# First mixer of a two-block transformer kernel: where the attention's pairs of heads stand among the slots of the recurrence

## The edit

The start slots of the pairs become a table: 16 starts over slots 0 to 38, so the last pair's product with v stands in slot 42. The product with v moves from ahead of the slot's projections to behind them. The parts of the output projection move from eight slots between 36 and 49 to slots 43 to 50, one in each. In slot 0 ScalarE's part of the modulation sum moves ahead of the first pair's exponentials. VectorE's loop gets one more slot, in which it adds the last part to the residual. Without the file's head, the whole diff:

```diff
@@ -226,7 +226,13 @@
 
 
 UNITS, PER_ROUND, SLOTS = 32, 8, 51
-CAT_SLOT, PARTS = 35, (36, 37, 38, 40, 42, 45, 48, 49)
+CAT_SLOT, PARTS = 42, (43, 44, 45, 46, 47, 48, 49, 50)
+PAIR_SLOTS = (0, 3, 6, 8, 11, 14, 16, 19, 22, 24, 27, 30, 32, 34, 36, 38)
+
+
+def pair_at(slot, lag):
+
+    return [p for p in range(len(PAIR_SLOTS)) if PAIR_SLOTS[p] == slot - lag]
 
 
 def heads_at(slot):
@@ -1156,10 +1162,8 @@
                 ins.then_inc(att_o, 1)
 
             for slot in range(SLOTS):
-                if slot < UNITS and slot % 2 == 0:
-                    pair_scores(slot // 2)
-                if 4 <= slot < UNITS + 4 and slot % 2 == 0:
-                    pair_out(slot // 2 - 2)
+                for p in pair_at(slot, 0):
+                    pair_scores(p)
                 recurrence(slot, False)
                 if slot >= UNITS + 3:
                     recurrence(slot, True)
@@ -1177,8 +1181,11 @@
                 if slot == 1:
                     mod_turn()
                     pe.wait_ge(mod_c, 3)
-                if 2 <= slot < UNITS + 2:
-                    pair_transposed(slot // 2 - 1, slot % 2)
+                for p in pair_at(slot, 4):
+                    pair_out(p)
+                for v in range(2):
+                    for p in pair_at(slot, 2 + v):
+                        pair_transposed(p, v)
                 if slot < UNITS + 3:
                     recurrence(slot, True)
                 if slot == PARTS[0]:
@@ -1966,8 +1973,9 @@
 
             for slot in range(SLOTS):
                 raw_inputs(slot)
-                if slot < UNITS and slot % 2 == 0:
-                    p = slot // 2
+                if slot == 0:
+                    mod_sum()
+                for p in pair_at(slot, 0):
                     w, c = P * (2 if p < 8 else 4), 2 * (p % 4)
                     act.wait_ge(att_m, p + 1)
                     for v in range(2):
@@ -1976,21 +1984,19 @@
                                              accum_out=st[:, 16 + c + v:17 + c + v])
                     act.wait_ge(att_x, p + 1)
                     nc.scalar.activation(st[:, 24 + c:26 + c], st[:, 48 + c:50 + c], ACT.Exp).then_inc(att_p, 1)
-                if 4 <= slot < UNITS + 4 and slot % 2 == 0:
-                    i, j = divmod(slot // 2 - 2, 4)
-                    act.wait_ge(att_o, slot // 2 - 1)
+                for p in pair_at(slot, 4):
+                    i, j = divmod(p, 4)
+                    act.wait_ge(att_o, p + 1)
                     nc.scalar.activation(e_oT[:, j, P * i:P * (i + 1)], mx[:, 3, 0:P], ACT.Copy).then_inc(att_d, 1)
-                if slot == 0:
-                    mod_sum()
                 if slot == 1:
                     mod_turn()
-                if 2 <= slot < UNITS + 2:
-                    p, v = slot // 2 - 1, slot % 2
-                    act.wait_ge(att_t if v else att_t0, p + 1)
-                    if v == 0:
-                        since(act, att_o, 0, p)
-                    w = P * (2 if p < 8 else 4)
-                    nc.scalar.activation(ePT[v][:, 0:w], mx[:, 2, 0:w], ACT.Copy).then_inc(att_pt if v else att_pt0, 1)
+                for v in range(2):
+                    for p in pair_at(slot, 2 + v):
+                        act.wait_ge(att_t if v else att_t0, p + 1)
+                        if v == 0:
+                            since(act, att_o, 0, p)
+                        w = P * (2 if p < 8 else 4)
+                        nc.scalar.activation(ePT[v][:, 0:w], mx[:, 2, 0:w], ACT.Copy).then_inc(att_pt if v else att_pt0, 1)
                 recurrence(slot)
             stage("hg_catT")
             for k in range(KD // 2, KD):
@@ -2697,24 +2703,23 @@
 
             e_sinks, e_less = (v.rearrange("p (v j) -> p j v", v=2) for v in (erow[:, 256:264], st[:, 56:64]))
             link(V.tensor_scalar(st[:, 56:64], erow[:, 256:264], -1.0, None, ALU.mult))
-            for slot in range(SLOTS):
+            for slot in range(SLOTS + 1):
                 if slot == 4:
                     dve.wait_ge(mod_red, 2)
-                if slot < UNITS and slot % 2 == 0:
-                    i, j = divmod(slot // 2, 4)
-                    w, c, S = P * (2 if i in CTX else 4), 2 * (j % 4), eS[slot // 2 % 2]
+                for p in pair_at(slot, 0):
+                    i, j = divmod(p, 4)
+                    w, c, S = P * (2 if i in CTX else 4), 2 * (j % 4), eS[p % 2]
                     mask = win[:, 0, 0:256] if i in CTX else win[:, i - 2, :]
-                    dve.wait_ge(att_s, slot // 2 + 1)
-                    since(dve, att_t, 0, slot // 2 - 1)
+                    dve.wait_ge(att_s, p + 1)
+                    since(dve, att_t, 0, p - 1)
                     link(V.scalar_tensor_tensor(S[:, :, 0:w], mx[:, 0:2, 0:w], HD ** -0.5, rep(mask, 1, [P, 2, w]),
                                                 ALU.mult, ALU.add))
                     link(V.reduce_max(st[:, 40 + c:42 + c], S[:, :, 0:w], AXX))
                     V.scalar_tensor_tensor(st[:, 8 + c:10 + c], st[:, 40 + c:42 + c], -1.0, e_less[:, j, :],
                                            ALU.mult, ALU.min).then_inc(att_m, 1)
-                    dve.wait_ge(att_m, slot // 2 + 1)
+                    dve.wait_ge(att_m, p + 1)
                     V.tensor_tensor(st[:, 48 + c:50 + c], st[:, 8 + c:10 + c], e_sinks[:, j, :], ALU.add).then_inc(att_x, 1)
-                elif slot < UNITS:
-                    p = slot // 2
+                for p in pair_at(slot, 1):
                     w, c, S = P * (2 if p < 8 else 4), 2 * (p % 4), eS[p % 2]
                     dve.wait_ge(att_p, p + 1)
                     link(V.tensor_tensor(st[:, 32 + c:34 + c], st[:, 16 + c:18 + c], st[:, 24 + c:26 + c], ALU.add))
```

## The program it belongs to

```python
def even_mixer(h_ctx, h_lat, w_in, w_out, ...):
    p, pc = split_parts(h_lat @ w_in, EVEN_PARTS), project_parts(h_ctx, w_in, ...)
    # attention: 8 query heads of 64, 2 key heads; the latent tokens see a window and the context
    a_lat = window_attention(q_lat, k_lat, v_lat, k_ctx, v_ctx, sink)
    a_ctx = context_attention(q_ctx, k_ctx, v_ctx, sink)
    # recurrence: 4 heads of 128, forwards and backwards, the context first
    o_fw, _ = gla_chunked(q_l, k_fw, i_l, lf_fw, s_fw)
    o_bw, _ = gla_chunked(flip(q_l), flip(k_bw), flip(i_l), flip(lf_bw), s_bw)
    b_lat = gated_head_norm(o_fw + flip(o_bw), p['b_g'], out_g)      # the same for the context
    y_lat = concatenate([a_lat, b_lat]) @ w_out
    y_ctx = concatenate([a_ctx, b_ctx]) @ w_out

def gla_chunked(q, k, v, log_f, s0):
    cum = cumsum(log_f in chunks); ref = cum[:, C // 2]
    o_intra = mask((q * exp(cum - ref)) @ (k * exp(ref - cum)).T) @ v
    o_inter, s = chunk_scan(q * exp(cum), k * exp(cum_last - cum), v, exp(cum_last), s0)
    return o_intra + o_inter, s
```

## The kernel as it stood

| | us |
|---|---|
| median of 3 runs | 2677.52 |
| lowest and highest | 2676.82 and 2678.36 |
| the profiled execution's own time | 2674.91 |
| its span in the trace | 2673.1 |
| TensorE busy in the span | 2563.6 |
| VectorE busy | 1520.0 |
| ScalarE busy | 647.0 |

### One profiled run, no edit

One profiled execution on the slowest core, in us unless ns is written; L12 is line 12 of the kernel. 1 busy time (PEld: TensorE's weight loads), 2 busy tenths in 40 slices (PEclk: granted clock), 3 DMA queues, 4 the chain that ended last, 5 costly groups with the idle time before them and its releaser, 6 DMA issues.

```text
span 2673.1 us, 38234 instructions
## 1 busy us (share of the span) xinstructions
PE 2563.6 (96%) x15612; PEld 1941.9 (73%) x15612; DVE 1520.0 (57%) x2971; ACT 647.0 (24%) x1707; POOL 0.2 (0%) x4
## 2 busy tenths in 40 slices
PE   6989899999999999999999999999999999999999
PEld 2545556888887864589996845658997864667999
DVE  4867656655777544116663664425774664433785
ACT  3134412111002110112212152232321134232320
POOL 0000000000000000000000000000000000000000
PEclk9999999999999999999999999999999999999999
DMA  8530114555574684335653433124664343114653
GB/s 334 197 92 25 39 57 135 180 154 163 204 282 173 226 306 160 110 95 159 176 176 126 158 80 110 64 95 129 172 188 149 126 126 95 64 64 132 168 175 125
DMA packets 335210, 386.99 MB, mean 145 GB/s; under 512 B 11052, under 2 KB 264124, under 8 KB 322620
## 3 DMA queue, kind: packets, MB, share of 16 engines
q1 hardware_dynamic: 332300, 378.15, 44.0%
q10 hardware_dynamic: 2736, 6.40, 0.7%
HBM read 383.47 MB, written 1.05 MB: 144 GB/s over the span
## 4 chain that ended last, share of the span: by engine, by line
PE 76%; DVE 10%; DMA 5%; issue 4%; ACT 4%; SPq 1%; ACTq 0%; DVEq 0%
PE acc L813 26%; PE acc L864 11%; PE mx L813 11%; PE acc L852 7%; PE acc L878 6%; PE acc L894 2%; PE acc L1122 2%; DMA mod_w<-in_w_ada 2%; DVE arena L2385 2%; PE acc L1172 2%; DMA mod_w<-in_mod_w 1%; PE mx L1515 1%; DVE arena L3180 1%; DVE hT L2418 1%; PE mx L986 1%
## 5 line engine op out<-in xcount | busy, mean ns | idle before, releaser
L813 PE MATMUL acc<-arena 128*128 128x128 f32 (+1 forms) x2184 | 353.2, 304 | 3.3 <-DVE arena L2929 1.0
L813 PEld LDWEIGHTS acc<-arena 128*128 128x128 f32 x2184 | 306.9, 192 | 21.8 <-ACT gate L2068 1.4
L864 PE MATMUL acc<-hT,ring 128*128 128x256 f32 (+1 forms) x1280 | 305.5, 401 | 2.2 <-ACT hT L1733 1.3
L864 PEld LDWEIGHTS acc<-hT,ring 128*128 128x128 f32 x1280 | 242.7, 190 | 63.1 <-issue 32.0
L2385 DVE SCALAR_TENSOR_TENSOR arena<-mod_w,vcols,arena 128x2048 f32<-128x2048 f32 x98 | 228.4, 2348 | 71.9 <-DMA mod_w<-in_w_ada 58.1
L852 PE MATMUL acc<-ring,hT 128*128 128x512 f32 x576 | 251.2, 597 | 5.9 <-ACT hT L1823 4.6
L878 PE MATMUL acc<-ring,hT 128*128 128x512 f32 x512 | 247.6, 605 | 0.7 <-ACT hT L1854 0.7
L852 PEld LDWEIGHTS acc<-ring,hT 128*128 128x128 f32 x576 | 109.4, 191 | 144.3 <-issue 139.5
L2745 DVE TENSOR_TENSOR arena<-ring 128x512 f32<-128x512 f32 (+1 forms) x136 | 91.8, 675 | 197.4 <-PE acc L813 182.7
L813 PE MATMUL acc<-hT,ring 128*128 128x128 f32 (+1 forms) x1208 | 187.0, 305 | 4.6 <-ACT hT L1823 2.2
L813 PE MATMUL acc<-arena,ring 128*128 128x128 f32 (+1 forms) x1160 | 182.8, 300 | 3.9 <-DVE arena L2796 2.4
(11 more groups left out here) (413 smaller groups left out, 3421.0 us busy)
## 6 DMA issues: line engine op xcount, KB each, us to landing
ring<-in_w_in SPq DMA_DIRECT2D x28, 2048.0 KB
mod_w<-in_w_ada SPq DMA_DIRECT2D x48, 1024.0 KB, 5.3
ring<-in_ffn_w_in SPq DMA_DIRECT2D x88, 512.0 KB
ring<-in_w_up SPq DMA_DIRECT2D x88, 512.0 KB
mod_w<-in_mod_w SPq DMA_DIRECT2D x40, 1024.0 KB, 4.9
ring<-in_odd_w_in SPq DMA_DIRECT2D x12, 2048.0 KB
ring<-in_ffn_w_out SPq DMA_DIRECT2D x16, 1024.0 KB
ring<-in_w_down SPq DMA_DIRECT2D x16, 1024.0 KB
```

Of the source, the lines that this page charges most:

```text
L813: ins = nc.tensor.matmul(out, w[:, k, :], h[:, k, :], start=start and k == 0, stop=stop and k == n - 1, skip_group_check=more)
L864: ins = nc.tensor.matmul(b[:, 0:hi - lo], w[:, k, P * f:P * (f + 1)], hT[:, k, lo:hi], start=k == 0, stop=k == KD - 1)
```

## Measured

Run time stayed within half a per cent, up by 0.27%.

The kernel became slower, by 7.5 us: 2684.78 us (median of 9 runs, 2682.92 to 2687.6) against 2677.27 us for the kernel before in the same runs, a ratio of 1.0027 with a 95% interval of 1.0018 to 1.0036. The profiled execution of the changed kernel has a span of 2683.0 us.

The account below looks back on a forecast made before the run. The prediction took TensorE to bound both stretches, with its idle time deciding the sum: 7 + 2 + 2 = 11 us off 2677.5 us gives 2666.5 us, range 2656 to 2677 us.

Parts of the forecast that it names:

- The change takes no matmul away, so the sum goes by TensorE's idle time: From first head projection to the transposes: TensorE idles 17.2 us and 11.7 us in two stretches; 11 us in all would go.
- About 7 of the 12 us that the product with v waits beside the projections would go: Slots 0 to 32: issued behind three projection matmuls of 2.84 us, the product with v would wait about 7 us less.
- Some 2 of the 3.0 us behind the modulation sum would go: Slot 0: ScalarE sums the modulation ahead of the first pair's exponentials, so some 2 of 3.0 us of waiting go.
- Three pairs to eight slots instead of four relieve VectorE and ScalarE: Slots 0 to 32: VectorE and ScalarE have less to do in each round; no separate size was given.
- About 2 us would come off the second stretch: Behind slot 32, 68.65 us before: TensorE idles between late pairs, the output projection runs densely; 2 us less.
- The way to the other side: Behind slot 32: four late pairs idle TensorE some 5 us each, its clock falls, about 2686 us; slower: 0.10.

## Afterwards

### Why the prediction was wrong

The main cause of the loss is the place of the attention's half of the output projection. Before, five of its eight parts stood in slots 36 to 42, where TensorE waits again and again for VectorE and ScalarE in the last heads' recurrence. Put behind these slots alone, with the pairs where they were before, they cost 13.5 us: the kernel took 2692.39 us, against 2678.85 us with the parts in their old slots and nothing else different. The slots that lost 17.5 us of matmuls (at full clock) became only 3.05 us shorter, and the end became 19.9 us longer. The parts had paid for themselves in two ways. They filled idle time: TensorE's idle time in slots 32 to 42 rose from 10.9 to 20.5 us when they left. And the clock was higher with them: it fell from 0.84 to 0.67, and the same matmuls of slots 32 to 50 were busy 7.2 us longer. The runs do not part these two further.

Against the kernel before in the same runs, the new order inside the slot, with the modulation sum moved ahead, changed 0.3 us (2678.85 against 2678.53 us), the order with the parts last cost 13.9 us, and the whole change 7.5 us. So the spread of the pairs gave back 6.4 us; between the two medians, of different sets of runs, it is 7.6 us.

Point by point:

- *The change takes no matmul away, so the sum goes by TensorE's idle time: 11 us less.* This step failed. From the first head projection to the transposes TensorE's idle time was 29.8 us against 28.9, and the same matmuls were busy 216.2 us against 210.2. The time of the matmuls was taken as fixed, and it was not, as the granted clock in slots 32 to 42 fell from 0.87 to 0.72.
- *About 7 of the 12 us that the product with v waits beside the projections would go.* The wait went, from 11.9 to 1.6 us in slots 0 to 31, yet the gain of 7 us did not come. With the order changed alone, it became 0, and 7.2 us of waits for ScalarE's copy of the keys came up in the same slots. The three projection matmuls hid one late copy, and TensorE then met the next. Idle time there fell by 2.9 us in that trace, and the kernel's time stayed within 0.1%.
- *Some 2 of the 3.0 us behind the modulation sum would go.* 0.8 us went. The wait became one of 2.2 us for the next step of the same sum.
- *Three pairs to eight slots instead of four relieve VectorE and ScalarE.* Slots 0 to 31 took 150.87 us instead of 170.49: 14.1 us less busy time, mostly matmuls that moved out, and 5.5 us less idle time. With the same order and the pairs still in every even slot the idle time was 15.3 us, against 11.7 us with the pairs spread, one trace of each. That VectorE's and ScalarE's lighter load did this is likely, but not shown. And the moved pairs come back behind.
- *About 2 us would come off the second stretch.* This is the term that was furthest off. The stretch from the end of the projections to the transposes grew from 68.65 to 95.11 us. TensorE's busy time in it rose by 20.0 us, more than the 14.1 us that left slots 0 to 31; its idle time rose by 6.4 us, from 11.7 to 18.2. Beyond the moved 14.1 us the stretch lost 12.4 us. That the output projection no longer fills was said in the prediction, but put into the sum at nothing, and only the gain of a dense run was counted. That this runs at full clock, 14.00 us for four parts, was right. But the five early parts had not cost their 17.5 us, they had cost about 3 us, and a dense run costs all of it.
- *The way to the other side* was named as four late pairs that leave TensorE idle some 5 us each and let its clock fall, to end at 2686 us. The time came close to that, 2684.78 us, in part by luck. The clock did fall, but the idle time rose by 6.4 us and not by 20, and the late pairs are not the cause: with the parts last and the pairs not late, slots 32 to 42 have 20.5 us of idle time instead of 18.2, the clock there is 0.67 instead of 0.72, and the kernel is slower still. The late pairs are the filler that partly replaced the better one.

How much of the loss the lower clock makes stays open. Sixteen matmuls that compute nothing of use, added to the changed kernel in slots 35 to 42, raised the clock there from 0.72 to 0.83 and shortened the busy time of the other matmuls by 6.2 us, but they were busy 19.1 us themselves, and the kernel became 7.9 us slower. So here raising the clock with such work did not pay. The Trainium skill prices time at a lower clock as that time times one minus the clock's ratio (TensorE: Matmul & The Clock Gate, Terms); by that an estimate for these slots would be 61.35 x (1 - 0.72) = 17 us. With the added matmuls the same estimate is 69.48 x (1 - 0.83) = 12 us, 5 us less, near the 6.2 us by which the other matmuls became shorter. That is busy time of TensorE; 18.2 of the 61.35 us are idle, and no run shows that the kernel would win the whole 17 us at full clock.

What stays open too is how much of the 6 to 8 us that the spread gives back could be had with some of the parts still in slots 36 to 42; each part needs the last pair, and no run tried a place between.

### What to carry to other kernels

Independent work that stands in a stretch where TensorE waits for a chain on other engines can cost only a small share of its own time, here 3 of 17.5 us, as it filled idle time and the other matmuls ran faster beside it; moved behind the chain it cost all of it. The share is not fixed: once four pairs stood in the same slots, 14.1 us of added matmuls cost 8.1 us. So before work is spread into such a stretch, look at what already fills it, and whether that filler depends on the work that is moved: here spreading its producers pushed the filler out. And when no matmul is taken away, the time of the matmuls still moves with the clock, so price both idle and busy time. Last, covering a wait for one engine need not win its time: ask which wait that engine will end next, and look at the idle time of the whole stage, not at one line of the list of waits.

### What the runs showed of the hardware

The granted clock of the same instructions differed between executions. The changed kernel with sixteen matmuls added in slots 35 to 42 has slots 0 to 31 unchanged, and in its profiled execution they took 154.62 us at a clock of 0.97, against 150.87 us at 0.99. This is the row of that stage of it:

```profile
147.86:302.48 154.62, 142.21 (x664) 75.65 (x664) 96.31 (x213) 65.69 (x158) 0.00 (x0) 0.97 0.18 44
```

Busy time rose by 3.0 us and idle time by 0.7 us, though the program is the same there. Ten runs of the kernel in which only the order inside the slot and the modulation sum were changed lay between 2673.21 us, at a mean clock of 0.994, and 2682.15 us, at 0.992. Differences of 3 us in one stage of one trace are therefore not read here as an effect, and the verdicts go by the medians.

Matmuls that compute nothing of use shortened the others: with them in slots 35 to 42 the granted clock of slots 32 to 42 was 0.83 instead of 0.72, and the other matmuls there were busy 37.0 us instead of 43.19. TensorE's clock has two levels, 1.2 and 2.4 GHz, and the mean of 0.72 is a mixture of the two: in the changed kernel the same sixteen instructions of a state update took 2.08 us at 324.61 us and 1.16 us at 352.23 us.
